# One decoder layer with product-key experts on one core: the value table folded beside the first attention, weights loaded by ScalarE's queue, x made by PE in the last stage

## The chip, the cores and the metric

The kernel runs on one core of a Trainium2 chip, in one launch. The metric is the device time of that core in microseconds, the median of the runs. All data are float32.

## The reference

What is computed, cut to its parts (`D` is 1024, 1024 tokens, 256 memory tokens):

```python
h = x
proj = rms_norm(h, norm_mix) @ w_in
o_mla = mla_attention(...)            # 8 heads, causal, 128-token blocks
o_dil = dilated_attention(...)        # 8 heads, three window/dilation pairs
h = h + concat(rms_norm(o_mla), rms_norm(o_dil)) @ w_out
q = rms_norm(h, norm_mem_q) @ w_q;  k, v = rms_norm(mem) @ w_kv      # 4 heads
h = h + (softmax(q @ k.T / 16) @ v) @ w_o
xn = rms_norm(h, norm_ffn)            # called x in the kernel
s = (xn @ peer_w_q) . sub_keys        # 8 heads x 2 halves x 128 keys
# top 16 of each half, top 16 of their 256 sums: 128 experts for each token
a = gelu(sum_d xn[d] * peer_u[expert, d])
h = h + sum_k softmax(best)_k * a_k * peer_v[expert_k]
out = rms_norm(h, norm_final)
```

## The kernel before

Tokens go in 8 chunks of 128. Weights that meet only fixed data are folded first: `mem_scores` is `w_q` times the memory's keys, `mem_values` is the memory's values times `w_o`, `peer_scores` is `peer_w_q` times the expert keys. All three tables go to HBM and are read back. The program is a row of blocks with a barrier between them:

1. `fold_weights`: transposes the memory, makes `k_t` and `v_t`, then eight tasks `mem_scores` and eight tasks `mem_values` on PE. A task fills one of four PSUM tiles `f_pair`; VectorE (for scores) or ScalarE (for values) empties it, and SyncE stores it.
2. `project_tokens` for chunks 0 to 2.
3. `attend` for chunks 0 to 2. Its loop runs over 48 units (3 chunks, 16 heads each). Each unit is scores on PE, shift by a bias table on VectorE, exp on ScalarE, transposes on PE, weighing on PE. Heads 8 to 15 of a chunk each need their own bias table (`a_tables`, three buffers, loaded by SyncE). Beside it `PeerFold` folds `peer_scores`: from unit 14 one task a unit, 32 in all, with one PSUM bank `g_scores`, so that a `make` on PE waits for the `keep` of the task before on VectorE. `load` (L1229 to L1236) puts all its weights on SyncE's queue at the start of the block.
4. `pick_chunks` for chunks 0 to 2, `project_tokens` and `attend` for chunks 3 to 7, and in the last block `pick_chunks` for chunks 3 to 7. Through all of these runs `Stream`, the list `ROWS` of 2048 rows (u row and v row of each of 1024 picks). GpSimd gathers each row from the expert tables into a ring; VectorE makes the dot product of a u row with x (L394); ScalarE makes gelu, coefficient and a diagonal matrix (L324); PE adds the v row by a matmul with that diagonal (L503), and VectorE adds the last 256 columns (L427).

The last block starts at row 640. From row 662 on one gather brings a u row and a v row together (1 MB for 128 tokens), the ring holds 12 rows, and PE takes 768 of the 1024 columns. Between the rows stand the steps of the chunks to come, at row numbers given by `FRONTS` (load of h1, memory attention, h2, norm, x, expert scores) and `CHOICES` (top-16 and gates on VectorE). Step x multiplies the normed rows by `norm_ffn`. In the last block the gain row is loaded for it into `e_h` each time (L1753), the product is stored to `next_x` (L1756), and ScalarE's queue loads it back into `s_scratch` and copies it to the PSUM tile `e_x_copy` (L316) when the chunk's first row comes.

Of the kernel before, what the change touches and what calls it, by code (L numbers as in the profile page):

```python
# [10 lines left out]
ALU = mybir.AluOpType  # L11
# [104 lines left out]
class Stream:  # L116
# [9 lines left out]
    def __init__(self, nc, io, sb, sb_early, sem, stages):  # L126
# [18 lines left out]
        self.x_copy = None  # L145
        self.part = None
# [45 lines left out]
        for s, (start, until, mode) in enumerate(self.stages):  # L192
# [7 lines left out]
            for c in range(1, CHUNKS):  # L200
                if start <= LAST_U[c - 1] < until:
                    self.load_x_at[LAST_U[c - 1] + 1 - (X_AHEAD if mode == "pe" else 0)] = c
                    self.x_loads[s, c] = 1 + max(self.x_loads.values())
                    if mode == "pe":
                        self.copy_x_at[LAST_U[c - 1] + 1] = c
                        self.copies[s, c] = len(self.copies) + 1
        used = [0] * WIDE_RING
        self.loads = []
        for n, slot in enumerate(self.slot):
# [5 lines left out]
            self.loads.append(used[slot])  # L215

# [66 lines left out]
    def scalar(self, until):  # L283
        act = self.nc.scalar
        for n in range(self.at["scalar"], until):
# [22 lines left out]
            if n in self.copy_x_at:  # L308
# [37 lines left out]
    def end_root(self, c):  # L346
# [3 lines left out]
        if c + 1 < CHUNKS and LAST_U[c] >= self.stages[-1][0]:  # L350
            act.wait_ge(self.x_copied, self.copies[len(self.stages) - 1, c + 1])
# [6 lines left out]
    def end_store(self, c):  # L358
# [3 lines left out]
        if c + 1 < CHUNKS:  # L362
            act.wait_ge(self.x_kept[c + 1], 32)
            act.dma_start(self.h[:, :], self.io["next_h"][c + 1]).then_inc(self.h_loaded, 16)
# [121 lines left out]
    def tensor(self, until):  # L486
        pe = self.nc.tensor
        for n in range(self.at["tensor"], until):
            kind, g = ROWS[n]
            if kind == "u" or self.pe_columns(n) == 0:  # L490
                continue
# [14 lines left out]
        self.at["tensor"] = max(until, self.at["tensor"])  # L506

# [35 lines left out]
def fold_weights(nc, io, ahead):  # L543
# [9 lines left out]
    with ExitStack() as ctx:  # L553
        sb, ps, sem = allocators(nc, ctx)
        ident = sb("f_ident", [P, P])
# [11 lines left out]
        w_o = w_big[:, :, D:2 * D]  # L567
        k_t = sb("f_k_t", [P, DT, MEM_LEN])
        v_t = sb("f_v_t", [P, DT, MEM_LEN])
        stage_v = sb("f_stage_v", [P, 2, D])  # L570
# [6 lines left out]
        o_loaded = sem("f_o_loaded")  # L577
# [10 lines left out]
        stored_v = [sem(f"f_stored_v{i}") for i in range(2)]  # L588
# [5 lines left out]
        tasks += [("mem_values", kt) for kt in range(DT)]  # L594
# [14 lines left out]
        def _(sp):  # L609
# [20 lines left out]
            sp.wait_ge(pair_filled, number[("v_t", 1)] + 1)  # L630
            sp.dma_start(w_o[:, :, :], io["w_mem_o"].rearrange("(t p) n -> p t n", p=P)).then_inc(o_loaded, 16)
# [7 lines left out]
            for kt in range(DT):  # L639
                wait_emptied(sp, "mem_values", kt)  # L640
                sp.dma_start(io["mem_values"][:, kt, :], stage_v[:, kt % 2, :]).then_inc(stored_v[kt % 2], 16)
            for i in range(2):
                sp.wait_ge(stored_v[i], 16 * DT // 2)
# [4 lines left out]
        def _(act):  # L648
# [18 lines left out]
            for n, (kind, i) in enumerate(tasks):  # L667
                if kind == "mem_scores":
                    gain_w_in(i)
# [10 lines left out]
                elif kind == "mem_values":  # L680
                    if i >= 2:
                        act.wait_ge(stored_v[i % 2], 16 * (i // 2))
                    act.activation(stage_v[:, i % 2, :], full[:, :], ACT.Copy).then_inc(act_emptied, 1)
# [32 lines left out]
        def _(pe):  # L716
            pe.wait_ge(small_loaded, 48)
            for n, (kind, i) in enumerate(tasks):
# [16 lines left out]
                elif kind == "mem_values":  # L735
                    pe.wait_ge(o_loaded, 16)
                    h, m = divmod(i, 2)
                    wait_emptied(pe, "v_t", 0)
                    wait_emptied(pe, "v_t", 1)
                    for c in range(2):  # L740
                        for j in range(2):
                            last = pe.matmul(to[:, BANK * c:BANK * (c + 1)], v_t[:, 2 * h + j, P * m:P * (m + 1)],
                                             w_o[:, 2 * h + j, BANK * c:BANK * (c + 1)], start=(j == 0), stop=(j == 1))
# [28 lines left out]
def project_tokens(nc, io, first, end, ahead=None, keep=None, stream=None, until=0):  # L772
# [6 lines left out]
    with ExitStack() as ctx:  # L779
# [8 lines left out]
        ident = stream.ident if woven else sb("p_ident", [P, P])  # L788
# [51 lines left out]
        ident_loaded = sem("p_ident_loaded")  # L840
# [28 lines left out]
        def _(sp):  # L869
# [22 lines left out]
            else:  # L892
                sp.dma_start(ident[:, :], io["identity"]).then_inc(ident_loaded, 16)
# [207 lines left out]
        def _(pe):  # L1101
# [94 lines left out]
            if not woven:  # L1196
                pe.wait_ge(ident_loaded, 16)
# [11 lines left out]
class PeerFold:  # L1209
# [6 lines left out]
    def __init__(self, nc, io, sb, ps, sem):  # L1216
        self.nc, self.io = nc, io
# [9 lines left out]
        self.tasks = [(four, t) for four in range(4) for t in range(DT)]  # L1227

    def load(self):  # L1229
        sp = self.nc.sync  # L1230
        sp.dma_start(self.gain[:, :], self.io["norm_ffn"]).then_inc(self.small_loaded, 16)
        sp.dma_start(self.keys[:, :, :], self.io["peer_keys_t"]).then_inc(self.small_loaded, 16)
        for four in range(4):
            at = slice(4 * four, 4 * four + 4)
            sp.dma_start(self.weights[:, at, :],
                         self.io["peer_w_q_t"].rearrange("(i p) d -> p i d", p=P)[:, at, :]).then_inc(self.weights_loaded[four], 16)  # L1236

    def make(self, n):
        pe = self.nc.tensor
        four, t = self.tasks[n]  # L1240
        pe.wait_ge(self.small_loaded, 32)
        pe.wait_ge(self.weights_loaded[four], 16)
        need(pe, self.kept, n)
        for i in range(4):
            last = pe.matmul(self.scores[:, P * i:P * (i + 1)], self.weights[:, 4 * four + i, P * t:P * (t + 1)],
# [944 lines left out]
```

## Time and profile before

| | |
|---|---|
| median of 3 runs | 3736.29 us (3732.97 to 3736.71) |
| profiled execution | 3751.86 us, its span 3750.1 us |
| PE busy | 2905.4 us (77%) |
| VectorE busy | 2445.4 us (65%) |
| ScalarE busy | 1338.3 us (36%) |
| DMA moved | 1297.11 MB, mean 346 GB/s |

The busy share is a mean over the blocks named above, which have different limits. So the stretches are read one by one: in each, which engine is busy throughout, or whether the DMA engines are, and what an idle engine waits for. DMA share is the mean busy share of the 16 DMA engines.

### The profile page before, as it was taken

The numbers are of one execution on the slowest core, as the hardware profiler recorded it, in microseconds if no ns is written. First come the engines' busy times: TensorE is split into PE (matmuls) and PEld (weight loads), VectorE is DVE, ScalarE is ACT, GpSimd is POOL, SyncE is SP. The second block draws the span as 40 slices with busy tenths as digits, with TensorE's granted clock in tenths as the row PEclk, the third lists the DMA queues.
The fourth block names the chain that finished last, engine by engine and source line by source line (L and its number), as shares of the span: only waits on it lengthen the run. The fifth ranks groups of instructions, "written<-read, shape, count | busy, mean of one in ns | idle before, by whom it ended". The sixth has DMA issues, their size and how long they took to land.

```text
span 3750.1 us, 35040 instructions
## 1 busy us (share of the span) xinstructions
PE 2905.4 (77%) x8920; PEld 1506.5 (40%) x8920; DVE 2445.4 (65%) x5651; ACT 1338.3 (36%) x3398; POOL 1384.7 (37%) x1367
## 2 busy tenths in 40 slices
PE   8987866975885799989588787787878777766665
PEld 7445533432442455555244333333333333322222
DVE  0102318787685577767248878877886887788665
ACT  2222212121232344453234434434443454334333
POOL 0000004444575466657323333333333333333332
PEclk9997977997897899999789999999999999998999
DMA  7546257678998999999989999999999999999998
GB/s 283 189 156 251 91 225 236 227 268 284 381 397 316 380 356 349 336 344 366 361 300 390 382 421 414 413 415 411 412 414 421 407 407 414 420 408 410 418 410 350
DMA packets 264967, 1297.11 MB, mean 346 GB/s; under 512 B 28224, under 2 KB 47040, under 8 KB 171072
## 3 DMA queue, kind: packets, MB, share of 16 engines
q0 software_dynamic: 195120, 1073.83, 72.9%
q1 hardware_dynamic: 64896, 203.74, 14.3%
q10 hardware_dynamic: 4752, 17.30, 1.2%
q8 instruction: 74, 1.21, 0.1%
q14 instruction: 125, 1.02, 0.1%
HBM read 1231.07 MB, written 63.70 MB: 345 GB/s over the span
## 4 chain that ended last, share of the span: by engine, by line
DMA 31%; issue 8%; DVE 5%; PE 5%; ACT 3%; POOL 0%; POOLq 0%; DVEq 0%; ACTq 0%; SPq 0%
DMA s_ring<-peer_uv,s_expert 18%; DMA e_more_slots<-peer_uv,s_expert 9%; PE e_acc L503 3%; DVE e_part L427 1%; PE e_product L2012 1%; DMA e_more_slots<-peer_v,s_expert 1%; DMA e_h<-norm_ffn_row 1%; DMA next_h<-e_h 1%; DVE s_ring L394 1%; ACT L341 1%; DVE e_work L1845 0%; DVE s_dots L394 0%; ACT s_diagonal L324 0%; DVE e_top_at L1849 0%; DMA s_scratch<-norm_final_row 0%
## 5 line engine op out<-in xcount | busy, mean ns | idle before, releaser
L503 PE MATMUL e_acc<-s_ring,s_diagonal 128*128 128x512 f32 (+1 forms) x2168 | 898.7, 543 | 392.6 <-ACT s_diagonal L324 367.8
L394 DVE CUSTOM_DVE_ANT_0 s_ring<-s_ring,e_x_copy 128x1024 f32<-128x1024 f32 x548 | 667.2, 1218 | 222.0 <-DMA s_ring<-peer_uv,s_expert 214.7
L503 PEld LDWEIGHTS e_acc<-s_ring,s_diagonal 128*128 128x128 f32 x2168 | 397.4, 199 | 954.6 <-ACT s_diagonal L324 598.5
L278 POOL DMA_INDIRECT s_ring<-peer_uv,s_expert x462 | 436.2, 944 | 794.9 <-DVE e_part L427 572.2
L278 POOL DMA_INDIRECT s_ring<-peer_u,s_expert x331 | 368.9, 1114 | 484.3 <-DVE s_expert L1949 272.5
L503 PE MATMUL e_acc<-e_more_slots,s_diagonal 128*128 128x512 f32 (+1 forms) x948 | 383.5, 531 | 155.3 <-ACT s_diagonal L324 144.0
L341 ACT ACTIVATE s_dots<-s_dots 128x1 f32<-128x1 f32 x704 | 142.2, 202 | 969.0 <-DVE s_dots L394 968.3
L278 POOL DMA_INDIRECT s_ring<-peer_v,s_expert x325 | 347.6, 1070 | 355.3 <-PE e_acc L503 106.3
L324 ACT ACTIVATE s_diagonal<-s_ident,s_gate 128x128 f32<-128x128 f32 x949 | 372.0, 399 | 218.1 <-PE e_acc L503 96.7
L394 DVE CUSTOM_DVE_ANT_0 s_ring<-s_ring,s_x 128x1024 f32<-128x1024 f32 x245 | 299.9, 1224 | 105.0 <-DMA s_ring<-peer_u,s_expert 92.8
L278 POOL DMA_INDIRECT e_more_slots<-peer_uv,s_expert x231 | 217.4, 941 | 403.7 <-DVE e_part L427 287.0
L394 DVE CUSTOM_DVE_ANT_0 e_more_slots<-e_more_slots,e_x_copy 128x1024 f32<-128x1024 f32 x231 | 281.7, 1219 | 111.6 <-DMA e_more_slots<-peer_uv,s_expert 108.5
L503 PEld LDWEIGHTS e_acc<-e_more_slots,s_diagonal 128*128 128x128 f32 x948 | 171.5, 198 | 402.0 <-ACT s_diagonal L324 255.0
L401 DVE SCALAR_TENSOR_TENSOR s_h<-s_ring,s_gate,s_h 128x512 f32<-128x512 f32 (+1 forms) x245 | 224.5, 916 | 79.2 <-DMA s_ring<-peer_v,s_expert 62.5
L2012 PE MATMUL e_product<-e_peer_scores,e_rows 128*128 128x512 f32 x512 | 248.6, 598 | 1.1 <-ACT e_rows L1785 1.1
L427 DVE SCALAR_TENSOR_TENSOR e_part<-s_ring,s_gate,e_part 128x256 f32<-128x256 f32 x474 | 227.5, 480 | 16.1 <-issue 8.2
L503 PE MATMUL a_acc<-s_ring,s_diagonal 128*128 128x512 f32 x340 | 186.4, 651 | 60.0 <-DMA s_ring<-peer_v,s_expert 46.7
L343 ACT ACTIVATE s_gate<-s_dots,s_gate 128x1 f32<-128x1 f32 x704 | 207.3, 294 | 22.8
L1458 ACT ACTIVATE a_probs_t<-a_turned 128x128 f32<-128x128 f32 (+7 forms) x128 | 83.3, 651 | 336.0 <-PE a_turned L1642 262.0
L427 DVE SCALAR_TENSOR_TENSOR e_part<-e_more_slots,s_gate,e_part 128x256 f32<-128x256 f32 x235 | 112.8, 480 | 45.7 <-DMA e_more_slots<-peer_v,s_expert 36.1
L1487 DVE CUSTOM_DVE_ANT_0 a_probs<-a_scores,a_tables 128x128 f32<-128x128 f32 (+7 forms) x128 | 96.4, 753 | 65.6 <-DMA a_tables<-score_bias 29.2
L1600 PEld LDWEIGHTS a_heads_out<-values_rest,a_probs_t 128*128 128x128 f32 x960 | 118.2, 196 | 49.5 <-ACT a_probs_t L1458 25.7
(240 smaller groups left out, 3622.9 us busy)
## 6 DMA issues: line engine op xcount, KB each, us to landing
w_in_kept<-w_in SPq DMA_DIRECT2D x8, 1104.0 KB
w_in_gained<-w_in_kept SPq DMA_DIRECT2D x8, 1104.0 KB
p_w_in<-w_in_gained SPq DMA_DIRECT2D x8, 1104.0 KB, 28.8
f_w_big<-w_mem_kv SPq DMA_DIRECT2D x4, 2048.0 KB, 16.6
g_weights<-peer_w_q_t SPq DMA_DIRECT2D x4, 2048.0 KB
peer_scores<-g_staged SPq DMA_DIRECT2D x32, 256.0 KB
e_mem_scores<-mem_scores SPq DMA_DIRECT2D x2, 4096.0 KB, 14.7
e_mem_values<-mem_values SPq DMA_DIRECT2D x2, 4096.0 KB, 24.9
```

Of the source, the lines that this page charges most:

```text
L278: pool.indirect_dma_start(out=to, out_offset=None, in_=table, in_offset=bass.IndirectOffsetOnAxis(ap=self.expert[c % PICK_BUFFERS][:, k:k ...
L324: act.activation(self.diagonal[:, made % DIAGONALS, :], self.ident[:, :], ACT.Copy, scale=self.coeff(g)).then_inc(self.diagonal_ready, 1)
L341: act.activation(self.active[:, k:k + 1], self.dots[:, k:k + 1], ACT.Gelu).then_inc(self.activated_alone, 1)
L343: act.activation(self.coeff(g), self.active[:, k:k + 1], ACT.Copy, scale=self.coeff(g)).then_inc(self.coeff_made, 1)
L394: dve.tensor_tensor_reduce(row, row, x[:, :], 1.0, 0.0, ALU.mult, ALU.add, self.dots[:, k:k + 1]).then_inc(self.u_used, 1)
L401: dve.scalar_tensor_tensor(self.h[:, rest], row[:, rest], self.coeff(g), self.h[:, rest], ALU.mult, ALU.add).then_inc(self.v_dve, 1)
L427: dve.scalar_tensor_tensor(part, row, self.coeff(g), part, ALU.mult, ALU.add).then_inc(self.v_dve, 1)
L503: last = pe.matmul(self.acc[:, at:to], self.diagonal[:, made % DIAGONALS, :], row[:, at:to], start=(n == group[0]), stop=(n == group[-1]))
L1458: act.activation(probs_t[:, u % 2, 0:P * nb], turned[:, 0:P * nb], ACT.Copy).then_inc(p_t_ready, 1)
L1487: dve.tensor_tensor_reduce(probs[:, u % 2, 0:nk], scores[u % 2][:, 0:nk], tables[:, i % SLOTS, 0:nk], -scale, 3e38, ALU.add, ALU.min, neg_ ...
L1600: last = pe.matmul(heads_out[:, HEAD * h:HEAD * (h + 1)], probs_t[:, u % 2, P * k:P * (k + 1)], keep["values"][:, k, HEAD * u:HEAD * (u + ...
L2012: made = pe.matmul(bank, b.rows[:, P * k:P * (k + 1)], table_of(number)[:, k, :], start=(k == 0), stop=(k == DT - 1))
```

## The change

- `fold_weights` loses its eight `mem_values` tasks. `PeerFold` becomes `SideFolds`: 16 tasks `values` (half a table row each, 2 matmuls) and then the 32 tasks `peers`, one a unit from unit 6 on, the last six behind the loop (three ahead of the transposes of the last mixed rows, three behind them). `w_o` lies in the place of the later half of the expert weights, so those two loads of 2 MB come on SyncE's queue when the last values task is stored.
- `w_o`, the gain, the keys and the first half of the expert weights are loaded by ScalarE's queue at the start of the first `attend`.
- One `ident` is loaded in `fold_weights` and kept for the first three blocks.
- The scaling of `w_in` by ScalarE (`gain_w_in`) moves ahead of the tasks `v_t` and the first four `mem_scores`.
- In `pick_chunks` h1 is loaded first, and `mem_scores` comes in four pieces, each with its own semaphore.
- In the last block step x is gone for chunks 3 to 7: no gain row, no store and no load of x. ScalarE makes eight diagonal matrices of the gain in `e_h`, and PE's `make_x` multiplies the transposed normed rows by them into `e_x_copy`. `e_h` and `e_rows` are held until then, so `FRONTS` starts later: the load at the row behind `make_x`, the rest 16 rows after it.

```diff
-        tasks += [("mem_values", kt) for kt in range(DT)]
...
-            sp.wait_ge(pair_filled, number[("v_t", 1)] + 1)
-            sp.dma_start(w_o[:, :, :], io["w_mem_o"].rearrange("(t p) n -> p t n", p=P)).then_inc(o_loaded, 16)
...
-                sp.dma_start(ident[:, :], io["identity"]).then_inc(ident_loaded, 16)
...
+class SideFolds:
...
+        self.w_o = self.weights[:, 2 * PEER_TABLES // 4:PEER_TABLES, :]
+        self.tasks = [("values", kt, half) for kt in range(DT) for half in range(2)]
+        self.values = len(self.tasks)
+        self.tasks += [("peers", four, t) for four in range(4) for t in range(DT)]
     def load(self):
+        act = self.nc.scalar
+        act.dma_start(self.w_o[:, :, :], io["w_mem_o"]...).then_inc(self.w_o_loaded, 16)
+        act.dma_start(self.gain...); act.dma_start(self.keys...)
+        for four in range(2):
+            self.load_four(act, four)
...
+            PEERS_FROM = 6
+            TAIL_PEERS = range(peers_until[-1], len(peers.tasks))
...
+    def make_x(self, c):
+        pe = self.nc.tensor
+        pe.wait_ge(self.gain_ready, DT * (c - FIRST + 1))
+        pe.wait_ge(self.u_used, PICKS * c)
+        for k in range(DT):
+            at = slice(P * k, P * (k + 1))
+            last = pe.matmul(self.x_copy[:, at], self.x_turned[:, at], self.gain_diagonal[:, at], start=True, stop=True)
+        last.then_inc(self.x_copied, 1)
...
-                    sp.dma_start(b.h[:, :], io["norm_ffn_row"].partition_broadcast(P)).then_inc(b.gain_loaded, 16)
...
+                    if name == "turn2_keep" and not gain_kept:
+                        act.wait_ge(stream.x_kept[chunks[f]], 16)
+                        for k in range(DT):
+                            act.activation(b.h[:, P * k:P * (k + 1)], b.ident[:, :], ACT.Copy, scale=b.gain[:, k:k + 1]).then_inc(stream.gain_ready, 1)
...
-FRONTS = [(ATTEND_REST, 705), (712, 894), (914, 1148), (1170, 1404), (1426, 1660)]
-CHOICES = [(705, 860), (894, 1094), (1150, 1350), (1406, 1606), (1662, 1862)]
+LOAD_ROWS = 16
+FRONTS = [(ATTEND_REST, 705), (769, 950), (1025, 1206), (1281, 1462), (1537, 1718)]
+CHOICES = [(705, 860), (950, 1140), (1206, 1400), (1462, 1656), (1718, 1900)]
```

SyncE's queue at the start of the first `attend`, before the change (`a_tables` are the bias tables, `g_weights` the expert weights):

```order
L1354 DMA a_tables<-score_bias 128x128 x2
L1349 DMA a_q_dil<-dil_q_t 128x512
L1391 DMA a_gain_mix<-grp_norm 128x8
L1392 DMA a_w_out<-w_out 128x8x1024
L1358 DMA a_residual<-x 128x1024
L1231 DMA g_gain<-norm_ffn 128x8
L1232 DMA g_keys<-peer_keys_t 128x2048
L1235 DMA g_weights<-peer_w_q_t 128x4x1024 x4
L1354 DMA a_tables<-score_bias 128x128
```

ScalarE at the same place now: five loads stand ahead of its first exp.

```order
L1223 DMA g_weights<-w_mem_o 128x8x1024
L1224 DMA g_gain<-norm_ffn 128x8
L1225 DMA g_keys<-peer_keys_t 128x2048
L1231 DMA g_weights<-peer_w_q_t 128x4x1024 x2
L1435 ACTIVATE a_probs,a_sums<-a_probs,a_neg_max 128x128
L1460 ACTIVATE a_probs_t<-a_turned 128x128
```

The fourth bias table on SyncE's queue now has only `w_out` and the residual ahead of it; ScalarE has 9 MB of loads ahead of its first exp.

PE in the last block where chunk 3 begins (row 767), now; before, the eight matmuls of L524 were not there and ScalarE copied x instead.

```order
L511 MATMUL e_acc<-s_ring,s_diagonal 128x512
L511 MATMUL e_acc<-s_ring,s_diagonal 128x256
L524 MATMUL e_x_copy<-e_h,e_rows 128x128 x8
L511 MATMUL e_acc<-s_ring,s_diagonal 128x512
L511 MATMUL e_acc<-s_ring,s_diagonal 128x256
L511 MATMUL e_acc<-e_more_slots,s_diagonal 128x512
```

ScalarE at that place before the change, with the load of x into `s_scratch` and behind it the rows of one pick:

```order
L324 ACTIVATE s_diagonal<-s_ident,s_gate 128x128
L307 DMA s_scratch<-next_x 128x1024
L341 ACTIVATE s_dots<-s_dots 128x1
L343 ACTIVATE s_gate<-s_dots,s_gate 128x1
L324 ACTIVATE s_diagonal<-s_ident,s_gate 128x128
```

The load is gone from ScalarE, and the writing of `e_x_copy` has moved from ScalarE to PE.

## Rows read from the trace of the kernel before

**Rows 1.** The page's chain of work that ended last, shares by line.

```profile
DMA s_ring<-peer_uv,s_expert 18%; DMA e_more_slots<-peer_uv,s_expert 9%; PE e_acc L503 3%; DVE e_part L427 1%; PE e_product L2012 1%; DMA e_more_slots<-peer_v,s_expert 1%; DMA e_h<-norm_ffn_row 1%; DMA next_h<-e_h 1%; DVE s_ring L394 1%; ACT L341 1%; DVE e_work L1845 0%; DVE s_dots L394 0%; ACT s_diagonal L324 0%; DVE e_top_at L1849 0%; DMA s_scratch<-norm_final_row 0%
```

**Rows 2.** Stretches: length, busy PE PEld DVE ACT POOL, clock, DMA share, GB/s.

```profile
272.10:476.50 204.40, 156.50 (x760) 107.24 (x760) 56.59 (x156) 56.44 (x168) 8.78 (x8) 0.83 0.48 172
1824.00:1990.00 166.00, 129.62 (x339) 67.18 (x340) 63.43 (x142) 55.36 (x150) 40.52 (x44) 0.85 0.88 334
1990.00:3710.00 1720.00, 1282.24 (x3237) 584.70 (x3236) 1365.43 (x3277) 734.15 (x2167) 620.14 (x658) 0.96 1.00 412
```

**Rows 3.** Timeline, end of the fold: start, duration, instruction, [idle before, releaser].

```profile
73.49 27.79 PE L752 MATMUL f_pair<-f_k_t,f_w_big 128*128 128x256 f32 x128
...
102.18 27.73 PE L742 MATMUL f_pair<-f_w_big,f_v_t 128*128 128x512 f32 x64 [0.90 <-DVE f_stage_s L710]
...
131.00 0.32 SPq L641 DMA_DIRECT2D mem_values<-f_stage_v  x1
134.62 0.33 SPq L893 DMA_DIRECT2D p_ident<-identity  x1
...
136.48 1.97 PE L1111 MATMUL p_turn_x<-p_ident,w_x_pair 128*128 128x128 f32 x8 [6.57 <-DMA p_ident<-identity]
```

**Rows 4.** Timeline, start of the first attention, PE, SyncE and VectorE.

```profile
275.29 0.43 SPq L1392 DMA_DIRECT2D a_w_out<-w_out  x1
275.96 1.23 PE L1583 MATMUL a_scores<-mla_k_t_first,a_q_mla 96*128 96x128 f32 x4 [10.34 <-DMA a_ident<-identity]
277.38 17.25 SPq L1235 DMA_DIRECT2D g_weights<-peer_w_q_t  x4
294.95 4.65 SPq L1354 DMA_DIRECT2D a_tables<-score_bias  x1
314.75 0.29 DVE L1487 CUSTOM_DVE_ANT_0 a_probs<-a_scores,a_tables 128x128 f32<-128x128 f32 x1 [23.59 <-DMA a_tables<-score_bias]
```

**Rows 5.** A stretch in it.

```profile
280.00:285.00 5.00, 5.00 (x21) 4.06 (x21) 1.16 (x8) 2.56 (x13) 0.00 (x0) 0.50 1.01 401
```

**Rows 6.** Timeline, a task of expert scores, and the end of that attention.

```profile
329.10 1.11 PE L1245 MATMUL g_scores<-g_keys,g_weights 128*128 128x128 f32 x8
...
443.93 0.75 DVE L1255 TENSOR_SCALAR g_staged<-g_scores,g_gain 128x512 f32<-128x512 f32 x1 [1.19 <-PE g_scores L1245]
...
451.98 1.97 PE L1608 MATMUL a_turned<-a_ident,a_mixed 128*128 128x128 f32 x8 [4.50 <-DVE a_mixed L1506]
```

**Rows 7.** Timeline, start of the first picking block.

```profile
485.87 1.02 ACT L1785 ACTIVATE e_rows<-e_product 128x1024 f32<-128x1024 f32 x1 [3.18 <-PE e_product L1995]
...
493.16 16.28 PE L2012 MATMUL e_product<-e_mem_scores,e_rows 128*128 128x512 f32 x32 [7.33 <-DMA e_mem_scores<-mem_scores]
```

**Rows 8.** Last block: a stretch, then the timeline around step x of chunk 3.

```profile
1890.00:1940.00 50.00, 39.57 (x100) 21.07 (x101) 22.25 (x41) 18.32 (x52) 9.32 (x10) 0.81 0.72 250
...
1929.20 2.93 PE L503 MATMUL e_acc<-e_more_slots,s_diagonal 128*128 128x512 f32 x4 [5.09 <-ACT s_diagonal L324]
1934.05 1.23 DVE L1882 TENSOR_TENSOR e_h<-e_rows,e_h 128x1024 f32<-128x1024 f32 x1 [5.79 <-DMA e_h<-norm_ffn_row]
1937.46 2.93 PE L503 MATMUL e_acc<-s_ring,s_diagonal 128*128 128x512 f32 x4 [3.62 <-ACT s_diagonal L324]
```

**Rows 9.** DMA issues: queue, count, KB each, median us to landing.

```profile
next_x<-e_h SPq DMA_DIRECT2D x8, 512.0 KB, 2.6
s_scratch<-next_x ACTq DMA_DIRECT2D x6, 512.0 KB
e_h<-norm_ffn_row SPq DMA_DIRECT2D x5, 512.0 KB
```

**Rows 10.** Last block: a front's stretch, one without steps, and PE's L2012.

```profile
2300.00:2330.00 30.00, 25.30 (x65) 11.52 (x66) 27.39 (x83) 10.18 (x35) 11.24 (x12) 1.00 1.01 420
3560.00:3590.00 30.00, 18.69 (x48) 8.12 (x48) 19.52 (x36) 10.92 (x38) 11.24 (x12) 1.00 1.01 419
...
L2012 PE MATMUL e_product<-e_peer_scores,e_rows 128*128 128x512 f32 x320 | 161.2, 594 | 0.0
```

More of the change, by code:

```diff
@@ L489, in tensor @@
             kind, g = ROWS[n]
+            if n in self.copy_x_at and self.x_by_pe(self.stage_of[n], self.copy_x_at[n]):
+                self.make_x(self.copy_x_at[n])
             if kind == "u" or self.pe_columns(n) == 0:
@@ L734, in _ @@
                                              mem_t[:, t, :], start=(t == 0), stop=(t == DT - 1))
[L735 to L743, printed above, removed]
                 elif kind == "mem_scores":
@@ L769, with project_tokens @@
     w_in_gained: object
-def project_tokens(nc, io, first, end, ahead=None, keep=None, stream=None, until=0):
+def project_tokens(nc, io, first, end, ident, ahead=None, keep=None, stream=None, until=0):
     with ExitStack() as ctx:
@@ L1238, in make, with load_four @@
+    def load_four(self, eng, four):
+        at = slice(4 * four, 4 * four + 4)
+        eng.dma_start(self.weights[:, at, :],
+                      self.io["peer_w_q_t"].rearrange("(i p) d -> p i d", p=P)[:, at, :]).then_inc(self.weights_loaded[four], 16)
     def make(self, n):
         pe = self.nc.tensor
-        four, t = self.tasks[n]
-        pe.wait_ge(self.small_loaded, 32)
-        pe.wait_ge(self.weights_loaded[four], 16)
+        kind, a, b = self.tasks[n]
         need(pe, self.kept, n)
-        for i in range(4):
-            last = pe.matmul(self.scores[:, P * i:P * (i + 1)], self.weights[:, 4 * four + i, P * t:P * (t + 1)],
-                             self.keys[:, 4 * four + i, :], start=True, stop=True)
+        if kind == "values":
+            pe.wait_ge(self.w_o_loaded, 16)
+            h, m = divmod(a, 2)
+            for j in range(2):
+                last = pe.matmul(self.scores[:, :], self.v_t[:, 2 * h + j, P * m:P * (m + 1)],
+                                 self.w_o[:, 2 * h + j, BANK * b:BANK * (b + 1)], start=(j == 0), stop=(j == 1))
+        else:
+            pe.wait_ge(self.small_loaded, 32)
+            pe.wait_ge(self.weights_loaded[a], 16)
+            for i in range(4):
+                last = pe.matmul(self.scores[:, P * i:P * (i + 1)], self.weights[:, 4 * a + i, P * b:P * (b + 1)],
+                                 self.keys[:, 4 * a + i, :], start=True, stop=True)
@@ L1250, in keep @@
         dve = self.nc.vector
-        four, t = self.tasks[n]
+        kind, _, t = self.tasks[n]
         dve.wait_ge(self.made, n + 1)
@@ L1265, in wait_stored, with attend @@
             self.nc.sync.wait_ge(self.stored[i], 16 * len(self.tasks) // 4)
-def attend(nc, io, keep, first, end, ident=None, stream=None, until=0):
+def attend(nc, io, keep, first, end, ident, stream=None, until=0, v_t=None):
     with ExitStack() as ctx:
@@ L1454, in _ @@
                 stream.scalar(begin)
+            else:
+                peers.load()
             softmax(0)
@@ L1546, in _ @@
                 stream.vector(until - TAIL + TURN_ROWS)
+            else:
+                for m in TAIL_PEERS[:3]:
+                    peers.keep(m)
             norm_mixed(COUNT - 1)
             keep_mixed_t(COUNT - 1)
+            if stream is None:
+                for m in TAIL_PEERS[3:]:
+                    peers.keep(m)
             if stream is not None:
@@ L1661, in _ @@
                 stream.tensor(until - TAIL + TURN_ROWS)
+            else:
+                for m in TAIL_PEERS[:3]:
+                    peers.make(m)
             turn_mixed(COUNT - 1)
+            if stream is None:
+                for m in TAIL_PEERS[3:]:
+                    peers.make(m)
             wait_mixed_t(COUNT - 1)
@@ L2102, in hybrid_layer @@
     with ExitStack() as first:
+        sb_first, _, _ = allocators(nc, first, "_first", side="right")
+        ident = sb_first("ident", [P, P])
         with ExitStack() as until_projected:
```

155 lines of the change are left out of this document (72 added, 83 removed).

## The prediction

> **What bounds the kernel now.** I read first the chain of waits [rows 1]: 27% of the span is the paired gathers of the last block, the largest item by far. Then the stretches [rows 2]. Between 1990 and 3710 us the DMA share is 1.00 at 412 GB/s while PE is busy 75% and VectorE 79% of the time. The reader is to see that nothing computed there sets the time; bytes do. At the start of that block (1824 to 1990) the share is only 0.88 and PE is close to full: 21 pairs and 22 single v rows share PE with the whole front of chunk 3. The first attention (272 to 476) is another case: DMA share 0.48, and PE 157 of 204 us, so its length is PE's work plus stalls. In the fold PE has no gap, 27.79 us of mem_scores and then 27.73 us of mem_values [rows 3]. So the change is priced in three coins: PE time in the first 480 us, stalls there, and bytes at the end.
>
> **The fold.** The 27.73 us of mem_values go, and with them the store that starts at 131.00; the next block starts at 134.62, 3.6 us after the last store's issue [rows 3]. Now the last mem_scores task ends at 73.49 + 27.79 = 101.3, VectorE empties it some 1.3 us later, and a store and the barrier cost the same 3.6 us or 1 more: the block ends at about 107, **-27.5 us**. The scaling of w_in by ScalarE moves ahead too, and 4 MB less stand before it on the queue, so it is not late. In the next block PE's first transposes wait until 136.48 for the identity [rows 3]; with x long normed they can start with the block: **-1.8 us**.
>
> **The first attention.** Before, PE starts at 275.96, and after ten units VectorE waits 23.59 us, from 291.2 to 314.75, for the fourth bias table, which stands behind w_out, keys and 8 MB of expert weights on SyncE's queue; SyncE itself is held 17.25 us by the four weight loads [rows 4]. That wait falls: only w_out and the residual (4.7 MB) are now ahead of the table. In its place comes a wait for w_o. It starts with w_out, and at 401 GB/s for both together [rows 5] the 8.4 MB of the two are there some 21 us after 273, at about 294. Also ScalarE can be held as SyncE was: it issues 9 MB ahead of its first exp, and by the 17.25 us for four loads I expect it free at about 285. Six units at 1.5 us each (ten in 15.2 us before) then reach unit 6 at 294 as well, where before unit 6 came at 285. So both costs fall on the same 9 to 10 us. The two shorter waits together replace 23.6 us by 9.6: **-14**.
>
> A page weighs in here. The Trainium skill, "DMA: Bandwidth & Descriptors", section "Issuing engines are not separate DMA queues", says that transfers of all issuing engines run on the same 16 DMA engines and that a second issuer saves only the time to initiate them. By it the table would see its bytes late whatever the queue: all 13.6 MB at 401 GB/s from 276 on end at 310, and unit 10, which I reach at about 310, would still wait for nothing. So rule and my course give the same sum here.
>
> The values tasks are the same PE work as in the fold, **+27.7**, and the clock in the first units is the lower level, 0.50 of full [rows 5], where the first two or three tasks take 3.4 instead of 1.7 us: **+4**. Of the 48 tasks 42 lie in units 6 to 47, so the peers tasks of units 46 and 47 add two times 1.11 us: **+2**. The last six run with nothing beside them. One is 1.11 us of matmul, 0.75 us of keep [rows 6] and the hops between them, which I put at 0.2 us each, so 2.3 us a turn. Three stand ahead of the transposes, where PE already idled 4.50 us [rows 6], three behind: 6 x 2.3 - 4.5 = **+9**. The two late weight loads (4.2 MB, 10.5 us at 401 GB/s) stand on SyncE's queue ahead of the tables of chunk 1's heads; the first of these is needed three units behind its issue, some 6 us: **0 to +8, taken +5**. Sum of this block -14 + 27.7 + 4 + 2 + 9 + 5 = +34, less what the waits on the single PSUM bank and ScalarE hide: PE was busy 156.5 of 204.4 us [rows 2], so besides the 23.6 us stall and 4 to 5 us at either end some 15 us of small gaps remain, in which values matmuls fit. I take 12 of them: **+22**, between +12 and +34.
>
> **Start of the first picking block.** PE waits 7.33 us for all of mem_scores; its rows are ready at 486.9 and it starts at 493.16 [rows 7]. With pieces of 1 MB the first is there long before: **-6.3 us**. Everything behind it up to the gathers hangs on this chain.
>
> **The last block, bytes.** Gone are 5 loads of the gain row, 5 stores of x and 5 of the 6 loads into s_scratch [rows 9], 15 x 0.52 MB. Two of chunk 3's lie where DMA was not full [rows 8], so 13 x 0.52 = 6.8 MB count, and at 412 GB/s [rows 2] that is **-16.5 us**.
>
> **The last block, chunk 3.** VectorE waits 5.79 us for the gain row and then 1.23 us for x; PE starves 5.09 and 3.62 us beside it and falls to the lower clock: the matmuls of one pick take 2.93 us [rows 8]. The step is gone, ScalarE's eight diagonals come in (at least 1.02 us, as one copy of the same 1024 columns [rows 7], and some three times that for eight starts): **-5**, between 0 and -10.
>
> **The last block, density.** A front's PE work is 320/5 = 64 records of L2012 at 0.594 us for the expert scores and as much again for the memory, 76 us with the slower ones, and less at the full clock: from the windows, 25.3 against 18.7 us in 30 [rows 10], 22% of PE over 234 rows, about 65 us. Squeezed into 165 rows (some 207 us) this is 31% on top of 62%, 93%. Add make_x, eight matmuls of 128 columns, by the eight transposes 1.97 us [rows 6], once a chunk, during which VectorE waits; the ring of six pairs at 2.5 us covers it. If PE falls behind, gathers stop and DMA idles. I charge **+3**; bounds 0 and +20 (4 fronts, 5 us each, as chunk 3's stall). VectorE's choices go from 200 rows to 190, 27.4 of 30 us [rows 10] becoming about 27.8: no charge.
>
> **Sum.** -27.5 - 1.8 + 22 - 6.3 - 16.5 - 5 + 3 = -32 us. It is made against the profiled 3751.86 us (span 3750.1), 15.6 above the median of the runs; the same difference is put on the median: 3736.3 - 32 = **3704 us**.
>
> **The rivals.**
> 1. *The move is a wash, bytes alone count.* If values tasks keep the lower clock and the tail is serial, the attention pays +34 or a little more, the start is -36: 3736 - 36 + 34 - 16.5 = 3718. For it: clock 0.83 in that block; against it: 15 us of gaps.
> 2. *Slower: the dense fronts make PE the bound of the last block.* The place is rows 785 to 948 and its three successors. If each front stretches its 207 us by more than 15 us (PE at 100% needs a front of 79 us instead of 65, as the unscaled 0.594 us records say, and clock drops after each wait), 4 x 15 = 60 us stand against the 35 us that the other lines gain: 3736 - 35 + 60 = 3761; from 9 us a front on the change is slower. Against it: the front of chunk 4 already ran at 182 rows.
> 3. *Bytes of the x traffic were free.* If gathers are limited by their own packets and the x traffic filled gaps, the 16.5 fall away: 3720. Against it: share 1.00 throughout.
> 4. *More is won:* chunk 3's stall whole (-10), attention +12: 3689.
>
> **How the numbers follow.** The forecast course with its bounds (3690 to 3714) has 0.50, rival 1 0.13, rival 2 0.10, rival 3 0.10, rival 4 0.17. About 0.2% (7.5 us) is what a measurement of this kernel can tell from no change. From these: faster 0.84, same 0.07, slower 0.09. The range 3683 to 3725 leaves out most of rival 2 and little more.
>
> **What would show it.** PE's next block starting near 107 us instead of 134.6; no wait of VectorE for a bias table of 20 us, but ScalarE's first exp late and PE waiting for w_o until some 22 us after the block's start; six tasks at the tail with PE gaps over 1 us; PE's first mem_scores matmul right behind ScalarE's copy; in the last block DMA share still 1.00 with 7.9 MB less moved; no wait on norm_ffn_row. Wrong would be: DMA share below 0.97 in the fronts of chunks 4 to 7, or ScalarE held for much longer than 10 us at the first attention's start.

## The result and the profile after

| | before | after |
|---|---|---|
| median of 9 runs each | 3734.42 us (3722.14 to 3738.7) | 3705.59 us (3688.27 to 3723.11) |
| profiled execution's span | 3750.1 us | 3703.0 us |
| DMA moved | 1297.11 MB | 1289.12 MB |

The ratio is 0.9933, 95% interval 0.9912 to 0.9954: 28.8 us faster by the medians, where 32 were forecast. The two profiled spans differ by 47.1 us, which is far more than the medians do. From the start of the first picking block to the start of the last block, the profile of before took 1824.06 - 476.55 = 1347.5 us, that of after 1801.57 - 476.28 = 1325.3. The change touches only the first 60 us of this code. The twelve experiments below, whether with the old code there or the new, took 1319 to 1334 us. So most of this 22 us belongs to one execution of the kernel before, and below only differences by block, or of medians, are used.

**The first three blocks.** PE's two waits early in the first attention before the change, the second of them the one for the fourth bias table (start, duration, instruction, [idle before, releaser]):

```profile
279.02 0.48 PE L1642 MATMUL a_turned<-a_ident,a_probs 128*128 128x128 f32 x1 [1.83 <-ACT a_probs L1435]
315.63 0.47 PE L1642 MATMUL a_turned<-a_ident,a_probs 128*128 128x128 f32 x1 [22.07 <-ACT a_probs L1435]
```

After the change, at the fold's end and at the start of the first attention:

```profile
71.59 3.62 PE L745 MATMUL f_pair<-f_k_t,f_w_big 128*128 128x256 f32 x16
...
100.67 0.36 SPq L647 DMA_DIRECT2D mem_scores<-f_stage_s  x1
104.58 0.34 SPq L884 DMA_DIRECT2D p_gain_c<-mla_q_norm  x1
104.63 1.94 PE L1101 MATMUL p_turn_x<-ident_first,w_x_pair 128*128 128x128 f32 x8 [5.24 <-PEq L83]
...
241.65 0.33 SPq L1350 DMA_DIRECT2D a_q_mla<-mla_q_t  x1
243.47 7.30 ACTq L1231 DMA_DIRECT2D g_weights<-peer_w_q_t  x2
250.80 1.28 ACT L1435 ACT_TABLE_LOAD   x1 [14.66 <-issue]
252.64 0.47 PE L1648 MATMUL a_turned<-ident_first,a_probs 128*128 128x128 f32 x1 [6.36 <-ACT a_probs L1435]
261.85 3.73 PE L1242 MATMUL g_scores<-g_weights,v_t_first 128*128 128x512 f32 x4
271.46 1.96 PE L1242 MATMUL g_scores<-g_weights,v_t_first 128*128 128x512 f32 x4
281.50 0.29 DVE L1489 CUSTOM_DVE_ANT_0 a_probs<-a_scores,a_tables 128x128 f32<-128x128 f32 x1 [10.12 <-DMA a_tables<-score_bias]
282.46 3.78 PE L1242 MATMUL g_scores<-g_weights,v_t_first 128*128 128x512 f32 x4 [8.13 <-DVE g_staged L1259]
```

The second block begins at 104.58 instead of 134.62 [rows 3], with no wait for an identity. In the attention ScalarE is held in its queue until 250.80 and PE waits 6.36 us for its first exp. At 261.85 there is no wait for w_o. The fourth bias table, for which VectorE waited until 314.75 before [rows 4], is waited for again, 10.12 us by VectorE and 8.13 by PE. Later in the block, behind the two late weight loads, and at its tail:

```profile
342.52 1.04 SPq L1231 DMA_DIRECT2D g_weights<-peer_w_q_t  x2
358.27 0.42 DVE L1489 CUSTOM_DVE_ANT_0 a_probs<-a_scores,a_tables 128x256 f32<-128x256 f32 x1 [11.15 <-DMA a_tables<-score_bias]
359.42 2.08 PE L1248 MATMUL g_scores<-g_keys,g_weights 128*128 128x128 f32 x8 [9.51 <-DVE g_staged L1261]
...
446.87 1.16 PE L1248 MATMUL g_scores<-g_keys,g_weights 128*128 128x128 f32 x8 [0.84 <-DVE g_staged L1261]
449.86 1.09 PE L1616 MATMUL a_turned<-ident_first,a_mixed 128*128 128x128 f32 x8 [1.83 <-DVE a_mixed L1508]
```

At the tail, PE waits 0.84 us for each of the last peers tasks and 1.83 us ahead of the transposes. The first picking block begins at 476.28, against 476.55 before: everything won in the fold is gone. The stretches (columns as in [rows 2]) of this attention, of chunk 3's front and of the rest of the last block, and one of the densest front:

```profile
241.65:476.28 234.63, 188.89 (x824) 118.70 (x824) 67.33 (x172) 56.52 (x168) 8.77 (x8) 0.87 0.50 185
...
1801.60:1965.00 163.40, 128.91 (x348) 66.57 (x348) 66.00 (x151) 56.51 (x160) 43.50 (x46) 0.90 0.91 345
1965.00:3663.00 1698.00, 1286.81 (x3306) 597.32 (x3307) 1357.96 (x3263) 740.68 (x2192) 616.20 (x655) 0.96 1.00 412
...
2196.00:2256.00 60.00, 57.56 (x144) 25.02 (x142) 39.05 (x72) 22.87 (x75) 22.49 (x24) 1.00 1.01 422
```

The attention takes 234.6 us against 204.4; PE's busy time rose by 32.4 us and its idle time fell by 2.2 only. Behind chunk 3's front the last block still runs at DMA share 1.00 and 412 GB/s; the lowest share of any 60 us there, up to 3680 us, is 0.97.

PE's side work in this attention (busy, mean ns, then idle before), the values tasks first:

```profile
L1242 PE MATMUL g_scores<-g_weights,v_t_first 128*128 128x512 f32 x64 | 38.5, 731 | 9.7 <-DVE g_staged L1259 9.7
L1248 PE MATMUL g_scores<-g_keys,g_weights 128*128 128x128 f32 x256 | 38.4, 296 | 15.6 <-DVE g_staged L1261 15.6
```

**The picking and last blocks.** PE's mem_scores start right behind ScalarE's copy; the whole of `make_x` for a chunk and VectorE's longest wait for it follow. All five waits for `make_x` together are 9.3 us, where the five waits for the gain row were 23.1:

```profile
486.42 2.08 PE L2041 MATMUL e_product<-e_mem_scores,e_rows 128*128 128x512 f32 x2 [1.11 <-ACT e_rows L1806]
...
1801.57 0.33 SPq L1766 DMA_DIRECT2D e_h<-h  x1
...
3362.45 2.28 PE L524 MATMUL e_x_copy<-e_h,e_rows 128*128 128x128 f32 x16
3364.76 1.22 DVE L400 CUSTOM_DVE_ANT_0 s_ring<-s_ring,e_x_copy 128x1024 f32<-128x1024 f32 x1 [3.93 <-PE e_x_copy L524]
```

The last block is 3703.0 - 1801.57 = 1901.4 us long, against 3750.1 - 1824.06 = 1926.0 [rows 2 give the stretches]. This length varies by 4 us at most between the profiles with one code of this block (below), so it is the measure for the late part.

### The profile page after: what moved, and what is told of

Read it like the earlier page. It is cut to its first block, busy times and chain, and to the rows that moved or that the text cites. A ratio compares the mean times of both kernels' runs of the same rounds, so it can differ in the third digit from the quotient of the medians.

```text
span 3703.0 us, 35227 instructions
## 1 busy us (share of the span) xinstructions
PE 2916.3 (79%) x9000; PEld 1519.0 (41%) x9000; DVE 2453.0 (66%) x5662; ACT 1336.8 (36%) x3425; POOL 1385.7 (37%) x1367
## 2 busy tenths in 40 slices
DMA packets 264679, 1289.12 MB, mean 348 GB/s; under 512 B 28320, under 2 KB 46880, under 8 KB 170016
## 4 chain that ended last, share of the span: by engine, by line
DMA 29%; issue 8%; PE 6%; DVE 5%; ACT 3%; POOLq 0%; POOL 0%; DVEq 0%; ACTq 0%
DMA s_ring<-peer_uv,s_expert 17%; DMA e_more_slots<-peer_uv,s_expert 10%; PE e_acc L511 4%; PE e_product L2041 2%; DVE e_part L433 2%; DMA s_scratch<-norm_final_row 1%; DMA s_ring<-peer_v,s_expert 1%; ACT L349 1%; ACT s_diagonal L332 0%; DVE s_ring L400 0%; ACT s_gate L351 0%; DVE s_dots L400 0%; DVE e_work L1872 0%; DVE e_more_slots L400 0%; DVE e_top_at L1876 0%
## 5 line engine op out<-in xcount | busy, mean ns | idle before, releaser
L286 POOL DMA_INDIRECT s_ring<-peer_u,s_expert x331 | 360.7, 1090 | 482.8 <-DVE s_expert L1976 279.9
L286 POOL DMA_INDIRECT s_ring<-peer_v,s_expert x325 | 357.6, 1100 | 337.2 <-PE e_acc L511 75.4
L400 DVE CUSTOM_DVE_ANT_0 s_ring<-s_ring,s_x 128x1024 f32<-128x1024 f32 x245 | 299.7, 1223 | 106.8 <-DMA s_ring<-peer_u,s_expert 98.0
L351 ACT ACTIVATE s_gate<-s_dots,s_gate 128x1 f32<-128x1 f32 x704 | 207.3, 294 | 22.9
L1608 PE MATMUL a_heads_out<-values_rest,a_probs_t 128*128 128x64 f32 x960 | 126.4, 283 | 12.4 <-ACT a_probs_t L1460 9.9
## 6 DMA issues: line engine op xcount, KB each, us to landing
f_w_big<-w_mem_kv SPq DMA_DIRECT2D x4, 2048.0 KB, 16.5
```

The source lines that it names most:

```text
L286: pool.indirect_dma_start(out=to, out_offset=None, in_=table, in_offset=bass.IndirectOffsetOnAxis(ap=self.expert[c % PICK_BUFFERS][:, k:k ...
L351: act.activation(self.coeff(g), self.active[:, k:k + 1], ACT.Copy, scale=self.coeff(g)).then_inc(self.coeff_made, 1)
L400: dve.tensor_tensor_reduce(row, row, x[:, :], 1.0, 0.0, ALU.mult, ALU.add, self.dots[:, k:k + 1]).then_inc(self.u_used, 1)
L1608: last = pe.matmul(heads_out[:, HEAD * h:HEAD * (h + 1)], probs_t[:, u % 2, P * k:P * (k + 1)], keep["values"][:, k, HEAD * u:HEAD * (u + ...
```

## The experiments

Each ratio is to the kernel before, run beside it, whose median was 3735.45 us beside E1 to E4, 3735.62 beside E5 to E8 and 3734.37 beside E9 to E12. Lengths of blocks come from each run's own timeline: the first instruction of SyncE's queue in a block to that of the next, or to the span's end.

| kernel | median us | ratio to before (95%) | fold | first attention | pick starts | last block |
|---|---|---|---|---|---|---|
| before | 3734.42 | | 134.6 | 204.5 | 476.5 | 1926.0 |
| after | 3705.59 | 0.9933 (0.9912 to 0.9954) | 104.6 | 234.6 | 476.3 | 1901.4 |
| E1 early part alone | 3734.22 | 0.9999 (0.9987 to 1.0012) | 106.3 | 234.4 | 477.8 | 1924.4 |
| E2 late part alone | 3702.57 | 0.9911 (0.9893 to 0.9928) | 132.5 | 205.0 | 475.5 | 1904.7 |
| E3 before, eight tables | 3727.38 | 0.9978 (0.9963 to 0.9993) | 134.4 | 199.0 | 471.3 | 1927.0 |
| E4 after, eight tables | 3703.86 | 0.9913 (0.989 to 0.9936) | 106.4 | 234.8 | 478.0 | 1902.5 |
| E5 row numbers alone | 3738.94 | 1.0015 (0.9999 to 1.0031) | 132.4 | 208.4 | 478.5 | 1929.6 |
| E6 after, 7.9 MB back | 3720.44 | 0.9957 (0.994 to 0.9974) | 106.8 | 237.2 | 481.3 | 1919.5 |
| E7 after, 23.6 MB more | 3749.07 | 1.0033 (1.0017 to 1.0049) | 104.8 | 242.4 | 484.5 | 1944.4 |
| E8 pieces alone | 3729.85 | 0.9985 (0.9969 to 1.0001) | 132.2 | 204.9 | 475.2 | 1928.1 |
| E9 before, loads spread | 3721.09 | 0.996 (0.9946 to 0.9975) | 132.2 | 191.4 | 461.2 | 1924.2 |
| E10 after, loads spread | 3699.36 | 0.9904 (0.9887 to 0.9921) | 104.6 | 229.6 | 471.3 | 1903.6 |
| E11 late part, loads spread | 3691.9 | 0.989 (0.9871 to 0.9908) | 134.7 | 192.1 | 464.4 | 1901.7 |
| E12 after, loads on SyncE | 3707.58 | 0.9932 (0.9915 to 0.995) | 104.9 | 236.5 | 477.1 | 1903.3 |

The first attention varies more than the last block. With the code of before it took 204.5 to 208.4 us in four profiles (before, E2, E5, E8; mean 205.7), with that of after 234.4 to 242.4 (after, E1, E6, E7; mean 237.2). A difference of a few microseconds there, of one profile against another, shows nothing unless a wait or the medians bear it out.

**E1 and E2: the two halves.** E1 takes the fold, the identity and the first attention of the change, with the old picking blocks; E2 the reverse.

```diff
-        tasks += [("mem_values", kt) for kt in range(DT)]
...
-        attend(nc, io, keep, 0, FIRST)
+        attend(nc, io, keep, 0, FIRST, ident, v_t=v_t)
```

```diff
+            if n in self.copy_x_at and self.x_by_pe(self.stage_of[n], self.copy_x_at[n]):
+                self.make_x(self.copy_x_at[n])
```

> The kernel before with the change of the first three blocks alone (values tasks beside the first attention, loads on ScalarE's queue, one identity, w_in scaled ahead); the picking blocks and the last block are the old ones. Theory: moving the values table gives back in the first attention what the fold wins, so the first picking block starts within 2 us of 476.5 and the time is 0 to -2 us against before. Rival (the recorded forecast): fold -29, attention +22, so picking starts near 469 and the time is -7 us.

> The kernel before with the change of the picking blocks alone (h1 first, mem_scores in four pieces, step x replaced by eight matmuls of PE, later fronts and choices). Theory: all of the change's gain lies here, -5.5 us ahead of the first picking block's h2 store and -20 to -25 in the last block, together -27 us (ratio 0.993). Rival: the late part gives only half of it, because the early part keeps some of the 30 us of the fold; then -15 us here.

E1 measured 1.2 us less than before, interval -5 to +4 us: no effect of the early part can be seen, and the recorded -7 lies just outside. E2 gave 33 us, all that the whole change gives. The rival to E2 falls.

**E3 and E4: more table buffers.** Eight buffers of 384 columns, all that chunks 0 to 2 need, in the memory of three of 1024.

```diff
-        SLOTS = 3
+        SLOTS = 8 if stream is None else 3
+        TABLE_COLS = P * end if stream is None else SEQ
```

> The kernel before with eight bias-table buffers of 384 columns in place of three of 1024 in the first attention (same memory), so that tables are loaded eight ahead. Theory: the wait of VectorE for the fourth table (23.59 us, PE idle 22.07) goes, nothing takes its place, and the first picking block starts near 454 us instead of 476.5: -22 us. Rival: the table wait only moves to another load (the expert weights or w_out are late in its place) and less than 10 us are won.

> The changed kernel with eight bias-table buffers of 384 columns in place of three. Theory: PE's two gaps for tables (8.13 and 9.51 us) go and the first picking block starts near 459 us instead of 476.3: -17 us; it ends about 5 us behind where the kernel before with eight buffers ends its attention, since PE's values work runs in part at the lower clock there. Rival: w_o is then the wait (its bytes come with 9 MB more from about 243 us on), and less than 8 us are won.

My theory fell in both: E3 shortened the block by 5.5 us instead of 22 (the median by 8.1, interval 3 to 14), and E4 did not shorten it. PE in E3, where chunk 1 begins:

```profile
319.42 1.22 PE L1584 MATMUL a_scores<-mla_k_t_first,a_q_mla 96*128 96x256 f32 x2 [19.11 <-DMA a_q_mla<-mla_q_t]
```

PE no longer waits for the table, and six units later the queries of chunk 1, 0.4 MB issued at 302.67 behind the same 14 MB (w_out, residual, keys, expert weights), are 19.11 us late. The rival (the wait moves on to another load) held. So the table alone was not the cause: in these kernels a small load issued behind the large ones landed when these had drained.

In E4 the rival had the size right and the place wrong: PE has no wait for w_o there. VectorE waits for its own stores of `g_staged` instead, 9.4 us for one of `mem_values` and 13.4 us for two of `peer_scores`, and 6.3 us for a table.

**E5 to E7: the terms of the last block.** E5 puts only the new row numbers into the kernel before. E6 and E7 add three and nine stores of 0.52 MB per chunk to the changed kernel, into a spare tensor; they compute nothing that is used.

```diff
+                        for i in range(3):
+                            sp.dma_start(io["spare"][c, i], mem_values[:, i % DT, :]).then_inc(spare_stored, 16)
```

> The kernel before with only the row numbers of the changed kernel (later FRONTS and CHOICES, load 16 rows ahead of the rest); step x with its gain row, store and load stays. Tells the density term from the rest. Forecast: denser fronts cost +3 us (0 to +20), so the last block takes 1926 to 1946 us against 1926. Rival: the old row numbers were themselves costly (a front began two or four rows behind the last u row of its predecessor), and the later ones win 3 to 8 us of the last block by themselves.

> The changed kernel with three more stores of 0.52 MB from the value table to a spare tensor in HBM at step h2 of each chunk 3 to 7, that is the 7.9 MB that the change took away, which nothing waits for until the block's end. If bytes set the time of the last block: +16 to +19 us against the changed kernel (15 x 0.52 MB at 412 GB/s), last block 1920 us. If the x traffic's bytes were free and only its waits counted (rival 3): 0 to +3 us, last block 1903.

> As the run before, with nine such stores for each chunk, 23.6 MB in all. If bytes set the time: three times as much, +52 to +57 us, last block 1957 us. If not: under +10 us.

With the late code of after, six profiles have a last block of 1901.4 to 1904.7 us, mean 1902.9; with that of before five (E8 among them) have 1924.2 to 1928.1, mean 1925.9. Against these E6 is +16.6 us and E7 +41.6, E5 +3.7. Medians agree: relative to the before beside them, E6 and E7 stand 13.7 and 42.3 us above after. Rival 3 is excluded: bytes that nothing waits for cost time. Nor is it SyncE that is held up by the stores: nine of them occupy its queue for 7.5 us at most, and its next issue comes over 100 us later. One limit remains: E6 adds 15 stores, where the change took away 5 stores and 10 loads, and no run tells these apart. The first 7.9 MB cost 2.1 us per MB, the next 15.7 MB 1.6, so less than the 2.4 of 412 GB/s; E7 missed its number by a quarter. E5's median is +3.3 us, and its interval (0 to +12) touches no change: its forecast of +3 stands, its rival of -3 to -8 falls.

**E8: pieces alone.** `step(0, "load")` first, then four loads of two eighths of `mem_scores`, each with its semaphore.

> The kernel before with h1 loaded first and mem_scores in four pieces in the picking blocks, nothing else. Theory: the first picking block's h2 store comes 5 us earlier (51 to 53 us behind the block's start against 57 to 58) and this reaches the end: -5 us. Rival: the gathers of the early rows are bound by something else and take it back before row 640; then the time is within 2 us of before.

The h2 store came 51.5 us behind the block's start, in the five kernels without pieces 57.1 to 58.3 (mean 57.8), in all nine with them 50.4 to 52.9 (mean 51.6); the median fell by 5.8 us. The interval just touches no change; the size agrees with the theory.

**E9 to E11: the large loads spread out.** E9 has eight tables as in E3, and three of the four loads of expert weights are issued one at a time from SyncE's loop:

```diff
+        FOURS_AT = [9, 17, 25]
...
+                if stream is None and n in FOURS_AT:
+                    peers.load_four(1 + FOURS_AT.index(n))
```

E10 does the same to the changed kernel, with w_o first on SyncE's queue and loads at units 9 and 14; its two late loads stay where they were. E11 is E9 with the late part.

> The kernel before with eight bias-table buffers and with three of the four 2 MB loads of expert weights issued later, at units 9, 17 and 25. Theory: what waited in both kernels was any small load issued behind 13.6 MB; with the big loads spread out PE's gap of 19 to 22 us goes, the first attention takes 182 us instead of 204.4 (eight buffers alone: 199), and the time is -22 us against before. Rival: PE's records alone set the length by then (156 us of work with the lower clock at the start), the clock sinks or another wait comes, and the attention takes over 190 us.

> The changed kernel with eight bias-table buffers, all loads on SyncE's queue with w_o ahead of w_out, and the first two loads of expert weights issued at units 9 and 14. Theory: PE's gaps of 6.4 (ScalarE held), 8.1 and 9.5 us (tables) go and the first attention takes 211 to 218 us instead of 234.6; the picking block starts near 457 us, at the same place as with the kernel before treated likewise, since the values work on PE only changes its place: -17 to -22 us against the changed kernel. Rival: placing the values beside the attention does hide some of their 27.7 us once the bytes are out of the way; then picking starts 5 us or more ahead of the run before.

> The kernel before with the picking and last blocks of the change, and eight table buffers and spread loads in the first attention; the values tasks stay in the fold. If the terms add: -33 (late part alone) and -22: -55 us against before, near 3681 us. If the later stages take the earlier start back (the row stream there is bound by its gathers): -33 to -45.

The attention's stretch and PE where chunk 1 begins, E9:

```profile
269.85:461.21 191.36, 159.00 (x760) 109.71 (x760) 56.75 (x157) 56.26 (x168) 8.77 (x8) 0.86 0.50 183
...
300.25 1.22 PE L1590 MATMUL a_scores<-mla_k_t_first,a_q_mla 96*128 96x256 f32 x2 [2.58 <-DMA a_q_mla<-mla_q_t]
```

and E10, with the groups of PE's and VectorE's side work (busy, mean ns, then idle before and its releasers):

```profile
241.70:471.31 229.61, 189.22 (x824) 121.71 (x824) 67.20 (x172) 56.18 (x168) 8.79 (x8) 0.87 0.52 189
...
L1239 PE MATMUL g_scores<-g_weights,v_t_first 128*128 128x512 f32 x64 | 35.0, 674 | 10.3 <-DVE g_staged L1256 7.3 <-DMA g_weights<-w_mem_o 2.9
L1258 DVE TENSOR_SCALAR g_staged<-g_scores,g_gain 128x512 f32<-128x512 f32 x32 | 24.0, 749 | 44.7 <-PE g_scores L1245 31.4 <-DMA peer_scores<-g_staged 13.3
L1256 DVE COPY g_staged<-g_scores 128x512 f32<-128x512 f32 x16 | 11.1, 691 | 35.4 <-PE g_scores L1239 25.7 <-DMA mem_values<-g_staged 9.6
```

E9 took the gap from 22.07 to 2.58 us, and 13 of these 19.5 us came through to the block's length and to the median (-13.3). The rest is PE's busy time, +2.5 us, and its waits for `keep`, 8.8 us instead of 5.1. By the mark set for it (over 190 us) the rival held. E10 shortened the block by 5 us, not 17 to 22, and its median stands 6 us below after's, relative to before, with intervals that overlap. VectorE waits 22.9 us in all for its own stores of `g_staged` to land, as it did in E4 (22.8), and these too stand behind large loads. SyncE in E10, just behind its two late weight loads:

```profile
335.28 1.03 SPq L1228 DMA_DIRECT2D g_weights<-peer_w_q_t  x2
...
338.53 1.48 SPq L1365 DMA_DIRECT2D h<-a_residual  x1
354.31 0.33 SPq L1361 DMA_DIRECT2D a_residual<-x  x1
```

`store_h1` waits for its own store to land, and nothing else is issued for 14 us; VectorE waits 7.75 and PE 6.06 us in that stretch. With loads spread in both, the picking block starts at 461.2 (E9) or 464.4 (E11) with the values tasks in the fold and at 471.3 with them beside the attention. E10's theory and its rival both fell: in these layouts the kernel with the values tasks beside the attention is 7 to 10 us later there. How much of this is the move itself is open, since E10 also loads w_o first and keeps its two late loads together. E11 took 42.5 us off before, not the 55 forecast, since E9 had given less than its 22; E2's -33 and E9's -13 add to -46, and the interval (-34 to -48) holds that. It is the fastest kernel here by its median; against E10, on the same chip, the medians differ by 7.5 us, and the intervals of the two ratios overlap.

**E12: the queue.** The changed kernel with its five early loads on SyncE's queue again, behind the residual.

> The changed kernel with the loads of w_o, gain, keys and two loads of expert weights on SyncE's queue behind the residual, where the kernel before had its loads. If the queue does not matter, only the order of bytes: ScalarE's first exp comes some 6 us earlier, w_o lands behind w_out, the fourth table still lands when 13.6 MB are through, attention 230 to 240 us, time within 3 us of the changed kernel. If ScalarE's queue is what shortened the table wait: VectorE waits some 20 us for the table again and the attention takes over 243 us.

PE in E12 at its first values task:

```profile
269.10 1.22 PE L1242 MATMUL g_scores<-g_weights,v_t_first 128*128 128x512 f32 x1 [12.46 <-DMA g_weights<-w_mem_o]
```

SyncE meanwhile, held on a load of 4 KB and on one table:

```profile
244.97 9.27 SPq L1224 DMA_DIRECT2D g_gain<-norm_ffn  x1
...
258.27 10.16 SPq L1358 DMA_DIRECT2D a_tables<-score_bias  x1
```

ScalarE is not held, w_o is 12.46 us late in return, VectorE's wait for the fourth table is 4.46 us, and the attention is 1.9 us longer. The median differs from after's by 2 us, which is within the noise. Which queue issues a load changed which wait shows, hardly their sum. The Trainium skill, "DMA: Bandwidth & Descriptors", section "Issuing engines are not separate DMA queues", says that DMAs started by ScalarE or SyncE run on the same 16 DMA engines and interleave, and that starting them on several engines saves only the time of starting them. E12's block agrees.

## Why the prediction was right, and where it was not

The number held (3704 forecast, 3705.6 measured, inside the range), but partly by luck: the first attention cost 8 us more than forecast and the last block gave 4.6 us more. By blocks, in the order below, the runs give -27.8 - 0.9 + 30.2 - 6.2 - 23.1 = -27.8 us.

- **Fold, -27.5 and -1.8.** Right. Over seven profiles each, the second block starts at 133.3 us on average with the old fold and 105.5 with the new: -27.8. The identity gave 0.9 us of its 1.8 (second block 137.8 us on average over seven profiles, 136.9 over the other seven).
- **First attention, +22.** Failed; +30.2 measured, and the step that failed is "The two shorter waits together replace 23.6 us by 9.6: -14". The gaps of PE that stand in its place are 6.36 (1.83 of them were there before, so 4.5), 8.13 and 9.51: 22.2 us against 22.07. E3 and E12 show why: the waits belong to 14 MB ahead of small loads, not to one table or one queue. The bytes themselves I had timed well: all 13.6 MB "end at 310", 38 us into the block, and the table came 39.9 us into it. What was wrong is that unit 10 would be reached only then. VectorE came to its shift at 271.4, 29.7 us in, because only two values tasks stood ahead of it: PE makes the scores of unit 10 ahead of the third task, at 270.75. The +5 for the late loads is the 9.51 and is too low.
- **The rest of that sum** came out near, but by cancelling. PE's busy time was to rise by 27.7 + 4 = 31.7 us and rose by 32.4, yet the values tasks took 38.5, the peers 38.4 instead of 36.7, and all other groups together 135.1 instead of 141.3 (mean granted clock 0.87 instead of 0.83; records overlap a little). The "+2" for two more peers tasks is a mistake, since there are 32 in both kernels (256 records), and 6.7 us of the tail's +9 is their own matmul time, counted in the block before already. The "12 of them" that were to be hidden covered these 8.7 us: idle time outside the gaps above was to fall by 2 + 9 - 12 = -1 and fell by 2.3 (47.9 - 22.07 = 25.8 us before, 45.7 - 22.2 = 23.5 after). How this divides between tail and hidden gaps was not separated.
- **So the early part** gave -1 (E1) and not -7. The attention's +30.2 lies nearer rival 1's +34 than my +22, and I gave rival 1 0.13. Its reasons did not come true, though: 12 of the 16 values tasks ran at the higher clock, and the tail's gaps were short.
- **Picking block, -6.3.** Right: -6.2 from start to h2 store over five and nine profiles, and in E8 it reaches the end (-5.8, interval -12 to +0.4).
- **Last block, -16.5 - 5 + 3 = -18.5.** Measured -23.1 (1925.94 to 1902.87). The bytes are -16.6 by E6, as forecast (I counted only 13 of the 15 transfers, at the full 2.4 us per MB); the density +3.7 by E5, whose median of +3.3 agrees, though one profile of a spread of 4 us is thin for it. What is left for step x, by subtraction and not by a run, is -10, the far bound of "-5, between 0 and -10". Chunk 3 shows about 5 of it: DMA share 0.88 in 166 us [rows 2] is 20 us idle, 0.91 in 163.4 is 15. The other 5 I can't place. E5's density was measured with the old step x in the way, and may be less without it; that stays open.
- **Rival 2** (PE bound in dense fronts) did not come: in the densest 60 us PE is busy 57.56 us at full clock and DMA stays at 1.01. It was near.
- **What would show it:** block near 107 (104.6), first exp late (held 9.0 us, its first exp 4 us later in the block than before), no wait on the gain row and DMA share 1.00 came; PE waiting for w_o did not (it is there in E12), and the tail's gaps were 0.84 us, not over 1; "no wait of VectorE for a bias table of 20 us" holds to the letter, but two of 10.12 and 11.15 us took its place.

## What to carry to other kernels

When an engine waits for a small load behind large ones, ask when all bytes ahead have drained and what else is issued meanwhile. Here more buffers (5.5 us in E3, none in E4) or another queue (2 us in E12) mostly chose who waits. Spread the large loads over the time in which their data are used, and count small stores among what is delayed. And check how much idle time a stage has that the moved work can use: here PE's busy time rose by 32.4 us and its idle time fell by 2.2, so the values tasks came back whole, with 7 us added by the lower clock.

## What the runs showed that was not expected

- The same values tasks took PE 27.73 us in the fold [rows 3] and 38.5 us of busy time beside the attention (35.0 in E10). Four of the 16 tasks ran at the lower of the two granted clocks, at 3.70 to 3.78 us each, the others at the higher at about 1.96. The lower clock thus accounts for 4 x 1.8 = 7 us of the 10.8; the rest is that a task by itself takes 1.96 us, where the fold's back-to-back ones took 27.73 / 16 = 1.73.
- Issue of loads can hold an engine: ScalarE 7.30 us for two of 2 MB, SyncE in E12 9.27 us on one of 4 KB, when large ones are ahead.
- Extra stores in the last block cost less than their bytes at the measured rate: 41.6 us for 23.6 MB, where 412 GB/s says 57. E7's trace shows where most of the difference went. Chunk 3's 163 us, where the DMA engines are not full, took 368 GB/s instead of 345, some 3.7 MB for nothing, and the long stretch behind them ran at 414 GB/s instead of 412, some 3.5 MB more in 1741 us:

```profile
1809.86:1973.00 163.14, 128.25 (x346) 66.86 (x347) 64.83 (x147) 56.64 (x159) 42.30 (x45) 0.89 0.94 368
1973.00:3714.00 1741.00, 1284.86 (x3309) 593.45 (x3308) 1359.12 (x3266) 740.13 (x2192) 617.12 (x656) 0.96 1.00 414
```
